# A two-layer hybrid step on one core: x loaded in five parts, first mixer's mixing inside the gate chunks, last chunk tile by tile

## What was changed

1. x is loaded tile by tile at five points of the first two and a half chunks, with a semaphore for each pair of tiles, and no longer by five loads in a row.
2. The spatial weights are masked and transposed during the three first chunks of the mixer; the cached window keys and values of the next head pair are loaded as soon as those of the present one are used; the queries of the next head pair are staged at step 26 of the chunk before (`NX`).
3. Tiles 4, 0, 1 and 2 are mixed at steps 20, 22, 28 and 30 of the two chunks of pair 1, and only tile 3 after them. The norms stay behind the second and the fourth key block.
4. The attention output of the samples is gated before the last sample gate and no longer behind it.
5. The last chunk of the last matrix is computed one tile at a time, in the order 0, 1, 4, 2, 3 (`gemm_tiles`). Each tile's residual, mean square, root, scale and store follow at once, and the last tile is scaled and stored in halves.

```diff
...
+LAST = [0, 1, 4, 2, 3]
...
-E_BANK = dict(qT=5, Kb=7, Ss=7, pTs=7, PVs=7, QK=5, QL=6, pT=6, PV=7)
+E_BANK = dict(qT=5, Kb=7, Ss=7, pTs=7, PVs=7, QK=5, QL=6, pT=6, PV=7, mixA=5, mixB=6)
+MIXED = [[4, 0], [1, 2]]
+MIX_POINTS = sorted(E_POINTS + [(20, "mixA0"), (22, "mixB0"), (28, "mixA1"), (30, "mixB1")])
...
-    plan.add("epre", [("kT", 5, True), ("kTs", 6, True), ("qTs", 7, True), ("wsT", 5, True)])
+    plan.add("epre", [("wsT", 5, True), ("kT", 5, True), ("kTs", 6, True), ("qTs", 7, True)])
     for pair in range(4):
-        plan.add(f"pair{pair}", [(n, E_BANK[n.rstrip("0123")], True) for _, n in E_POINTS] + acc_uses("acc", ALL), trips=2)
+        plan.add(f"pair{pair}", [(n, E_BANK[n.rstrip("0123")], True) for _, n in (MIX_POINTS if pair == 1 else E_POINTS)] + acc_uses("acc", ALL), trips=2)
         if pair == 1:
             sqrt("ln", 5)
-            plan.add("mixv", [((t, q), 5 + q, True) for t in ALL for q in range(2)])
+            plan.add("mixv", [(q, 5 + q, True) for q in range(2)])
...
-            for t in ALL:
-                if t % 2:
-                    sp.wait_ge(y_act, t // 2 + 1)
-                else:
-                    sp.wait_ge(y_vec, t // 2 + 1)
+            for j, t in enumerate(LAST[:-1]):
+                sp.wait_ge(y_act, j + 1)
                 dst = O.y_prompt[0, t * P:(t + 1) * P, :] if t < NT else O.y_sample.rearrange("b t d -> (b t) d")
                 sp.dma_start(dst, xg[0:rows(t), t]).then_inc(y_out, 16)
-            for s, n in ((mem_stored[0], 4), (mem_stored[1], 4), (outs_done, 6), (vn_out, 1), (x_saved, 5), (rstate_out, RH), (mt_out, 2 * RH), (y_out, 5)):
+            sp.wait_ge(y_vec, 2)
+            sp.dma_start(O.y_prompt[0, LAST[-1] * P:(LAST[-1] + 1) * P, D // 2:D], xg[:, LAST[-1], D // 2:D]).then_inc(y_out, 16)
...
+            def gemm_tiles(L, stage, tag, tiles, groups, g0, k0):
+                for t in tiles:
+                    pe.wait_ge(*is_free(stage, (tag, t)))
+                    for g in range(groups):
+                        slot = (g0 + g) % RING
...
+                            k, hi, lo = k0 + GK * g + kk, whi[:, slot, kk], wlo[:, slot, kk]
+                            first, last = g == 0 and kk == 0, g == groups - 1 and kk == GK - 1
+                            if t < NT:
+                                tok = slice(t * P, (t + 1) * P)
...
+                        if t == tiles[-1]:
+                            mm.then_inc(w_used, 1)
+                        elif g == groups - 1:
+                            mm.then_inc(full[t], 1)
...
                     if ch == 3 and g:
+                        if g == 1:
+                            pe.wait_ge(xp_in[1], 32)
                         xt_half("n0", (1, g - 1), X[:, 2:4], g - 1)
...
                 elif ch == 2:
                     if g == 0:
-                        pe.wait_ge(x_in, 80)
+                        pe.wait_ge(xp_in[0], 32)
                     xt_half("n0", (0, g), X[:, 0:2], g)
                 elif ch == 3 and g % 2:
+                    if g == 1:
+                        pe.wait_ge(xp_in[2], 16)
                     xt_s("n0", ("s", g // 2), X, 4 * (g // 2), 4)
...
+            def ws_step(step):
+                if step == 2 * PT:
+                    pe.wait_ge(ws_ready, 1)
+                    pe.wait_ge(*is_free("epre", "wsT"))
+                    bk = bank_of("epre", "wsT")
+                    for g in range(BG):
+                        mm = tp(bk[:, g * P:(g + 1) * P], wraw[:, g])
+                    mm.then_inc(FULL("epre", "wsT"), 1)
             for ch in range(3):
-                gemm(Lin(base + GPC * ch), "kvq", ch, width=256 if ch == 0 else CW, between=n0_step if ch == 0 else None)
+                gemm(Lin(base + GPC * ch), "kvq", ch, width=256 if ch == 0 else CW, between=(n0_step, None, ws_step)[ch])
...
-            pe.wait_ge(ws_ready, 1)
-            pe.wait_ge(*is_free("epre", "wsT"))
-            bk = bank_of("epre", "wsT")
-            for g in range(BG):
-                mm = tp(bk[:, g * P:(g + 1) * P], wraw[:, g])
-            mm.then_inc(FULL("epre", "wsT"), 1)
+            def mix(t, q, bk):
+                r = rows(t)
+                pe.wait_ge(vn_ready, 1 + (t + 1) % 5)
+                for g in (2 * q, 2 * q + 1):
+                    mm = pe.matmul(bk[0:r, (g % 2) * 256:(g % 2) * 256 + 256], wsT[:, g] if t < NT else wsTs[0:r, g],
+                                   Z[0:r, t, AW + 256 * g:AW + 256 * g + 256], start=True, stop=True)
+                return mm
...
+                elif kind in ("mixA", "mixB"):
+                    mm = mix(MIXED[i][int(name[-1])], int(kind == "mixB"), bk)
...
+                if pair == 1:
+                    for i in range(2):
+                        gemm(Lin(base + GPC * (5 + i)), stage, "acc", i, between=lambda step: window_steps(stage, 2 + i, i, step))
+                    for q in range(2):
+                        pe.wait_ge(*is_free("mixv", q))
+                        mix(NT - 1, q, bank_of("mixv", q)).then_inc(FULL("mixv", q), 1)
+                    continue
...
-                if pair == 1:
-                    for t in ALL:
-                        pe.wait_ge(vn_ready, t + 1)
-                        for q in range(2):
-                            pe.wait_ge(*is_free("mixv", (t, q)))
-                            bk = bank_of("mixv", (t, q))
-                            for g in (2 * q, 2 * q + 1):
-                                lhs = wsT[:, g] if t < NT else wsTs[0:NS, g]
-                                mm = pe.matmul(bk[0:rows(t), (g % 2) * 256:(g % 2) * 256 + 256], lhs,
-                                               Z[0:rows(t), t, AW + 256 * g:AW + 256 * g + 256], start=True, stop=True)
-                            mm.then_inc(FULL("mixv", (t, q)), 1)
...
-                for n in range(4):
+                for n in range(4 - l):
                     gemm(Lin(plan.groups[st + "o"]), st + "o", n, groups=2, g0=2 * n, k0=12,
                          between=lambda step: out_step(n, step))
+                if l == 1:
+                    gemm_tiles(Lin(plan.groups[st + "o"]), st + "o", 3, LAST, 2, 6, 12)
...
+            def first_x(t):
+                src = I.x_prompt[0, t * P:(t + 1) * P, :] if t < NT else I.x_sample.rearrange("b t d -> (b t) d")
+                act.dma_start(X[0:rows(t), t], src).then_inc(xp_in[t // 2], 16)
...
-                    if g == 2:
-                        load_x(False)
+                    if g in (4, 7):
+                        first_x(g // 7)
...
+                    if g in (2, 5):
+                        first_x(2 + g // 5)
                 elif ch == 2:
+                    if g == 0:
+                        first_x(NT)
                     hi_half("n0", (0, g), g, 0, "norm_mix0")
+                    if g == 5:
+                        act.wait_ge(xp_in[1], 32)
                     if g in (1, 3, 5):
...
                     hi_half("n0", (1, g - 1), g - 1, 256, "norm_mix0")
+                    if g == 3:
+                        act.wait_ge(xp_in[2], 16)
...
+            def load_window(j, which):
+                dst, src = ((Kraw, I.cache_win_k), (Vraw, I.cache_win_v))[which]
+                act.dma_start(dst, src[0].rearrange("b w k d -> b w (k d)")[j]).then_inc(kb_in, 16)
             def kvq_steps(n):
                 small_loads(n)
                 if n == 2:
                     sqrt(plan.st["n0"], 5)
+                    load_window(0, 0)
+                    load_window(0, 1)
+                if n == 2 * GPC + 3:
+                    act.wait_ge(*is_full("epre", "wsT"))
+                    copy(wsT, bank_of("epre", "wsT")[:, :].rearrange("p (g n) -> p g n", n=P)).then_inc(FREE("epre", "wsT"), 1)
...
+                    if kind in ("Kb", "PVs") and not (isinstance(j, int) and j == DEC_B - 1):
+                        load_window(j + 1, kind == "PVs")
+            def mixed(t, q, bk, done):
+                r = rows(t)
+                for n in range(2):
+                    g = 2 * q + n
+                    bias = bs[:, g:g + 1] if t < NT else bss[0:r, g:g + 1]
+                    ins = act.activation(Z[0:r, t, AW + 256 * g:AW + 256 * g + 256], bk[0:r, n * 256:(n + 1) * 256], ACT.Identity, bias=bias)
+                ins.then_inc(done, 1)
...
-                for point, name in E_POINTS:
-                    if point in steps:
+                for point, name in MIX_POINTS if stage == "pair1" else E_POINTS:
+                    if point in steps and name[:3] == "mix":
+                        act.wait_ge(*is_full(stage, name, i))
+                        if name == "mixA0" and i == 0:
+                            act.wait_ge(vn_out, 16)
+                        mixed(MIXED[i][int(name[-1])], int(name[3] == "B"), bank_of(stage, name), FREE(stage, name))
...
                 if pair == 0:
                     norm_sqrt(0)
+                    act.wait_ge(vn_ready, 1)
```

(169 more changed lines are left out.)

19 lines of the change are left out of this document (10 added, 9 removed).

## The computation

```python
def even_layer_prompt(x, g_mix, w_in, sinks, w_s, b_s, lnv_g, lnv_b, w_out):
    q, k, v, ga, u, vb, gb = split_even(rmsnorm(x, g_mix) @ w_in)
    ...
    a = sink_window_attention(qb, kb, vbk, pos, k_pos, sinks).reshape(bsz, seq, A_WIDTH)
    vn = standardize(vb) * lnv_g + lnv_b
    bo = spatial_gate(u, vn, w_s, b_s)      # u * (tril(w_s) @ vn + b_s), per chunk of 128 tokens
    return even_output(x, a, ga, bo, gb, w_out), ...

for layer in range(DEPTH):
    ...     # even_layer_* for layer 0, odd_layer_* (retention) for layer 1
    mk, mv = memory_kv(mem_prompt, norm_mem[layer], w_xk[layer], w_xv[layer])
    xp = cross_attend(xp, ..., w_xo[layer], mk, mv)
    xs = cross_attend(xs, ..., w_xo[layer], cache_mem_k[layer], cache_mem_v[layer])
y_prompt, y_sample = rmsnorm(xp, norm_final), rmsnorm(xs, norm_final)
```

## Where the time went without the edit

| | us |
|---|---|
| median of 3 runs | 3292.56 |
| lowest and highest | 3290.37, 3297.68 |
| the profiled execution, its own time | 3291.87 |
| its span in the profile | 3290.1 |

### One profiled run, no edit

How to read it: one execution, slowest core, us unless ns; L and a number is a source line. 1 busy time by engine, 2 the same in 40 slices (tenths; PEclk the granted TensorE clock), 3 DMA queues, 4 the chain that set the end, 5 groups by cost and what they waited for, 6 DMA issues and landing times.

```text
span 3290.1 us, 41429 instructions
## 1 busy us (share of the span) xinstructions
PE 3193.2 (97%) x14963; PEld 2513.5 (76%) x14963; DVE 985.3 (30%) x1736; ACT 993.9 (30%) x1515; POOL 1057.9 (32%) x444
## 2 busy tenths in 40 slices
PE   7999999999999899999999999999999999999997
PEld 6887777777888787786877777786877768878875
DVE  2302243233113432414142332413233351120335
ACT  5623334233223342222213122221313231222333
POOL 5732222322333133232323233232323323333321
PEclk9999999999999999999999999999999999999998
DMA  7423221222323333334334333434333462332332
GB/s 244 151 83 93 67 72 57 66 72 77 117 78 109 122 132 115 130 119 134 119 128 131 102 123 111 139 114 134 125 122 114 128 221 95 118 96 80 106 123 84
DMA packets 211004, 374.18 MB, mean 114 GB/s; under 512 B 20401, under 2 KB 59281, under 8 KB 207569
## 3 DMA queue, kind: packets, MB, share of 16 engines
q1 hardware_dynamic: 137744, 233.34, 22.8%
q10 hardware_dynamic: 73104, 138.57, 12.4%
HBM read 312.68 MB, written 60.16 MB: 113 GB/s over the span
## 4 chain that ended last, share of the span: by engine, by line
PE 77%; DVE 4%; DVEq 1%; ACT 1%; issue 0%; DMA 0%; ACTq 0%
PE bank L619 18%; PE bank L621 18%; PE bank L620 18%; PE bank L623 5%; PE bank L624 5%; PE bank L661 3%; PE bank L1155 2%; PE bank L1151 1%; PE bank L1117 1%; PE bank L645 1%; PE bank L647 1%; PE bank L646 1%; PE bank L1108 1%; DVE ret_split L2343 1%; PE bank L1147 1%; DVEq L1884 1%
## 5 line engine op out<-in xcount | busy, mean ns | idle before, releaser
L596 POOL TENSOR_TENSOR w_lo<-w_raw,w_hi 128x1024 fp32r<-128x1024 f32 x440 | 1057.7, 2404 | 2186.9 <-ACT w_hi L1222 2186.6
L619 PE MATMUL bank<-w_hi,xT_hi 128*128 128x512 f32 (+1 forms) x2752 | 1121.8, 408 | 12.4 <-ACT R L1234 8.2
L621 PE MATMUL bank<-w_hi,xT_lo 128*128 128x512 f32 (+1 forms) x2752 | 1073.5, 390 | 0.0
L620 PE MATMUL bank<-w_lo,xT_hi 128*128 128x512 f32 (+1 forms) x2752 | 1071.2, 389 | 0.0
L1222 ACT ACTIVATE w_hi<-w_raw 128x1024 fp32r<-128x1024 f32 x440 | 466.2, 1060 | 1397.2 <-PE bank L624 1260.8
L619 PEld LDWEIGHTS bank<-w_hi,xT_hi 128*128 128x128 f32 x2752 | 520.4, 189 | 146.3 <-issue 45.2
L621 PEld LDWEIGHTS bank<-w_hi,xT_lo 128*128 128x128 f32 x2752 | 519.5, 189 | 110.1
L620 PEld LDWEIGHTS bank<-w_lo,xT_hi 128*128 128x128 f32 x2752 | 521.0, 189 | 107.2 <-issue 11.5
L623 PE MATMUL bank<-w_hi,xT_sample 128*128 128x512 f32 (+1 forms) x784 | 316.3, 404 | 3.6 <-DVE R L1970 2.9
L624 PE MATMUL bank<-w_lo,xT_sample 128*128 128x512 f32 (+1 forms) x784 | 304.8, 389 | 0.0
L1234 ACT ACTIVATE R<-bank 128x512 f32<-128x512 f32 (+5 forms) x238 | 119.6, 508 | 393.7 <-PE bank L661 270.8
(11 more groups left out here) (195 smaller groups left out, 2314.0 us busy)
## 6 DMA issues: line engine op xcount, KB each, us to landing
w_raw<-in_w_in_ret SPq DMA_DIRECT2D x128, 512.0 KB, 3.7
w_raw<-in_w_in_even SPq DMA_DIRECT2D x80, 512.0 KB, 3.6
w_raw<-in_w_in_ret SPq DMA_DIRECT2D x128, 256.0 KB, 2.9
R<-in_state_ret ACTq DMA_DIRECT2D x64, 512.0 KB, 4.5
out_ret_state_sample<-R ACTq DMA_DIRECT2D x64, 512.0 KB, 3.0
w_raw<-in_w_out_ret SPq DMA_DIRECT2D x64, 512.0 KB, 3.7
w_raw<-in_w_out_even SPq DMA_DIRECT2D x32, 512.0 KB, 3.7
mix_scratch<-R ACTq DMA_DIRECT2D x16, 576.0 KB, 3.8
```

The costliest lines, as they stand in the source:

```text
L596: pool.tensor_tensor(wlo[:, s], raw[:, s], whi[:, s].bitcast(F32), ALU.subtract).then_inc(lo_ready, 1)
L619: pe.matmul(acc, th[:, k, tok], hi[:, kk, 0:width], start=first, stop=False)
L620: pe.matmul(acc, th[:, k, tok], lo[:, kk, 0:width], start=False, stop=False)
L621: mm = pe.matmul(acc, tl[:, k, tok], hi[:, kk, 0:width], start=False, stop=last)
```

## Timing with the edit

Change in run time: -1.4%.

The changed kernel takes 3248.16 us (median of 4 runs, 3244.98 to 3248.97), against 3291.83 us for the kernel before timed beside it: 0.986 of it, 95% interval 0.9848 to 0.9872, or 43.7 us less. The forecast was 3257 us. The profiled execution took 3248.56 us, with a span of 3246.8 us.

A forecast was written before the change was run, and what follows sets the result against it. TensorE is busy for 3,193 of 3,290 us, so gains must come from its gaps, the low clock beside them, or the tail: 8 + 5 + 6 + 10 + 0.5 + 5.5 = 35 us, giving 3257 us, range 3245 to 3270.

The forecast's parts named there:

- Opening: Start of the second weight chunk: loading x in spaced parts gives back about 8 us with the slow matmuls.
- Before the first gate chunk: Window load 2.5 us late and masked spatial weights 2.0 us more wait; both move earlier, with some clock 5 us.
- Query staging: Next query staging: 5.3 us of waits go away with staging at step 26 of the chunk before; with the clock 6 us.
- Mixing: Block between 526 and 547 us, 6.6 us of it waits on ScalarE; 40 matmuls stay at about 9 us; net 10 us.
- Sample gates: Earlier sample gates save under 1 us, because the last multiply merely changes places; counted as 0.5 us in the sum.
- Tail: Last chunk tile by tile: last tile scaled near 3280, its single store ends near 3284.5; saves 5.5 us.
- The way to slower: Second pair: crowded VectorE and ScalarE stall TensorE at half clock, tail reloads a 1.3 us table; 3,302 us; slower 0.03.

## Looking back

### Why the prediction was right in its direction and range, and where its sum missed

The main cause of the measured 43.7 us is that six gaps of TensorE were closed or shortened in a kernel where it is busy for 97% of the span, and that the low clock beside five of them went too. The two traces put 8.4 us on the opening, 7.1 us on the stretch before the first gate chunk, 6.8 us on the start of pair 1, 10.0 us on the mixing, 5.6 us on the sample gates and 5.5 us on the tail; a smaller gain in pair 3 (1.4 us) and small losses behind (2 us) bring this to 42.8 of the 43.3 us by which the two spans differ. No single part explains it: put back alone, the three largest (the loads of x, the query staging, the mixing block) cost 7 to 14 us each. The stretch before the first gate chunk and the tail were not put back alone; their share is read from the traces before and after.

The forecast was 35 us. Of the 8.7 us that it lacked, 5.1 us are the sample gates, whose mechanism it had wrong, and 4.3 us are low clock that it under-counted before the first gate chunk (2.1 us) and around the waits for the query staging (2.2 us); the small losses behind, 2 us, it did not count.

- **Opening, where TensorE waits for weights that five loads of x crowd out: forecast 8 us, and right.** The wait at the second weight chunk fell from 8.0 to 2.1 us and the gain there is 8.4 us. With the loads alone put back in a row the kernel took 12.5 us more, and with the spaced loads alone the kernel before took 10.2 us less; the crowded opening waited 14.1 us in one trace and 8.0 us in another. So the part is real and pays without the others, and its size is less certain than one trace made it look.
- **Before the first gate chunk, where the window load and the mask on the spatial weights come late: forecast 5 us, measured 7.1 us.** The waits were read rightly (2.5 us on the window load, 2.0 us on the masked weights). The clock was under-counted: it was granted at 0.57 from 263 to 271 us, where TensorE was busy for 6.05 of 8 us, and at 1.00 in the changed kernel. The 0.43 that is missing from the clock over those 6.05 busy us is 2.6 us by estimate, where the forecast had left 0.5 us for it; 4.5 us of waits and 2.6 us make the 7.1.
- **Query staging, moved into the chunk before: forecast 6 us, measured 6.8 us at the start of pair 1 and 1.4 us more in pair 3.** The clock was under-counted here too: behind the wait of 4.3 us it was granted at 0.53 over 7 us with 5.78 us busy, 2.7 us by the same estimate, where the forecast had 0.7 us. With the staging alone put back the trace is 9.0 us behind (8.6 us by the ratios of the times), with waits of 4.1, 2.2 and 1.0 us. The second of them did not exist in the kernel before, where the mixing block stood in front of it; the worth of a part depends on what else is there.
- **Mixing, moved from a block of its own into the chunks of pair 1: forecast 10 us, measured 10.0 us.** With the block alone put back the trace shows 6.3 us of waits on ScalarE's evacuation and 7.4 us of cost, at full clock. In the kernel before the block ran at 0.83, which by estimate is 2.5 us (0.17 of 14.82 busy us) and would make the difference; no run shows that it is all of it. The moved matmuls are not free: just before the block, the kernel that has it is 6.3 us further on, for the 32 matmul records that it has not yet run, 0.20 us each, where the forecast counted 0.22.
- **Sample gates: forecast under 1 us, measured 5.6 us. This step failed.** The prediction reckoned that the last multiply merely changes places with another, which takes TensorE's wait of 5.0 us for a wait on the end of the sample's gate chain. The releaser of that wait in the trace is the attention gate multiply (L2162), and what it gives TensorE is a bank: the transposes of column block 10 go into the bank that the first of the two multiplies frees. The whole chain's end is waited for only later. On VectorE before and after:

```profile
799.44 0.68 DVE L2104 TENSOR_TENSOR R<-R 64x512 f32<-64x512 f32 x1 [0.70 <-ACT R L1520]
800.28 1.46 DVE L2162 TENSOR_TENSOR R<-bank,R 64x512 f32<-64x512 f32 x2 [0.16 <-issue]
```

```profile
763.45 1.45 DVE L2181 TENSOR_TENSOR R<-bank,R 64x512 f32<-64x512 f32 x2
764.99 0.74 DVE L2047 TENSOR_SCALAR R<-bank,stat 64x512 f32<-64x512 f32 x1
...
767.27 0.68 DVE L2197 TENSOR_TENSOR R<-R 64x512 f32<-64x512 f32 x1 [0.70 <-ACT R L1596]
```

  Before, the two bank-reading multiplies (L2162) come last; after, they come first (L2181), ahead of the sample sum and its gate. TensorE's transposes, before and after:

```profile
801.01 1.12 PE L661 MATMUL bank<-cst,R 128*128 128x128 f32 x4 [4.98 <-DVE R L2162]
```

```profile
764.18 0.66 PE L690 MATMUL bank<-cst,R 128*128 128x128 f32 x4 [1.86 <-DVE R L2181]
```

  They start at 801.01 us before and at 764.18 us after, 3.1 us earlier beyond the 33.7 us already gained up to there, and 2.5 us of half clock go with it. With the order alone put back the wait was 5.0 us again, the next chunk came 4.4 us later by the trace, and the kernel took 3253.3 us against 3248.2.
- **Tail, the last chunk tile by tile: forecast 5.5 us, measured 5.5 us, in part by luck.** The forecast had the last tile scaled some 13 us after the last matmul's start and its store over 4.5 us after that. The scaling was over after 11.0 us (3240.3 us against 3229.31 us) and the span ended 6.5 us later, so two errors of 2 us cancel. The forecast had about 4 us for a tile on VectorE; the first residuals of the five tiles start at 3220.55, 3224.56, 3227.78, 3231.70 and 3235.09 us, 3.2 to 4.0 us apart. The table of the root was loaded once, at the first tile (1.28 us), so the feared reload for each tile did not come.
- **The way to slower, in which mixing, norms and softmax crowd VectorE and ScalarE in the second pair, did not open.** TensorE was busy for all 20 us of the window at the end of pair 1, with the norms, the mixing and the softmax on VectorE and ScalarE beside it.

The clock as the rows show it: in the kernel before it was 0.57, 0.53 and 0.57 in the stretches around waits of 2.5, 4.3 and 5.0 us, a stay at 1.2 GHz for most of each, and 1.00 in the changed kernel. The Trainium skill, TensorE: Matmul & The Clock Gate, Part 1, says that "the default state is throttled, and activity releases the throttle". The traces agree: when the gap at the sample gates was filled with matmuls, the clock stayed at 1.00 and 5.7 us of delay remained 5.7 us, while an empty gap turned 3.1 us of delay into 4.4 us in one trace and 5.6 us in another. The Trainium skill, the same page, Terms, puts the penalty of a throttled stretch at its length times the share of the clock that is held back. The trace agrees at the sample gates of the kernel before: 0.43 of 5.99 busy us is 2.6 us by estimate, and 2.5 us were lost.

### What to carry to other kernels

Read the releaser of a wait down to what it hands over: a bank, a buffer or a value. The multiply that frees a bank wants to come first even where the chain as a whole gets no shorter, and here that was worth 5 us that a reckoning of the chain's length did not see. Where one engine is busy for 97% of the span, price each of its gaps with the low clock behind it, from the windows' clock column; but take that share as uncertain: one and the same gap of 5.0 us cost 2.5 us of clock in one trace and 1.3 us in another, and one and the same block ran at 0.83 in one trace and at 1.00 in another.

### What the runs showed that was not expected

- Eighteen unused float32 matmuls added to TensorE's program ahead of the retention layer cost about 22 us there, in the one execution that was made: 2.6 to 4.3 us in each of six passes of its loop. TensorE waits 2.1 to 2.9 us for "issue", with no semaphore behind it, and over the next 5 us the clock is 0.66 to 0.70 in five of them and 1.00 in the sixth, the one that lost 2.6 us. Without them the same stretch has no such wait. The Trainium skill, Runtime: NRT & Kernel Launch, Instruction fetch mechanics, says that a taken branch whose target is not in the present window of the instruction memory forces a fetch before execution goes on; the once-per-pass wait fits that, but no run here tells it from another cause.
- The same crowded opening made TensorE wait 8.0 us in one trace and 14.1 us in another, with the same loads issued at the same point of the program.
- The mixing block ran at a clock of 0.83 in the kernel before and at 1.00 when it was put back into the changed kernel, with nearly the same waits (6.6 and 6.3 us).
